# Pairwise sums of a retention head on GpSimd, with its variance, root and normed rows moved in the order of work

### Which function is being tuned?

```python
def retention_mixer(h, w_in, gn_g, gn_b, w_out, pos, state0):
    ...
    q, k, v, g = jnp.split(h @ w_in, [RET_QK, 2 * RET_QK, 2 * RET_QK + RET_V], axis=-1)
    ...
    o, state = retention_scan(q, k, v, state0)
    mu = jnp.mean(o, axis=-1, keepdims=True)
    var = jnp.mean(jnp.square(o - mu), axis=-1, keepdims=True)
    o = ((o - mu) * lax.rsqrt(var + EPS)).reshape(b, t, RET_V) * gn_g.astype(jnp.float32) + gn_b.astype(jnp.float32)
    y = (jax.nn.silu(g) * o.astype(h.dtype)) @ w_out
    return y, state
```

### What was edited?

GpSimd adds the two tiles of a head's outputs (OP) and the two tiles of its squares (OQP), in buffers that the rotary tables no longer need; mean and variance are then one product each in place of two. The variance of head h-1 is no longer before the values of head h, but inside the first gate projection of round h, after its first block (in the last round: behind the values; for the last head: at the fourth block of the output projection). On ScalarE the root of head h-1 goes behind the copies of head h's outputs and the split of a chunk; on VectorE the copy of head h's state goes ahead of the normed rows of head h-1. The last head's mean and variance use another bank. A few semaphores of the even layer are shared to free some; those lines are left out here.

```diff
@@ -234,6 +234,7 @@
         assert T + NT <= CONST["below"][0] - at_rn
         OD = SQ[:, 0:4, :].rearrange("p (u a) t -> p u a t", u=2)
         OQ = SQ[:, 4:8, :].rearrange("p (u a) t -> p u a t", u=2)
+        OP, OQP = (const_(x).rearrange("p (a n) -> p a n", a=2) for x in ("cos", "sin"))
 
         MORE = region("moe", "MORE", MRING - RING, CW)
         used["moe"] = 2 * H * T + 2 * RV
...
@@ -410,6 +411,10 @@
         def gates_in(h):
 
             return [n for n in ((2 * h + 4, 2 * h + 5) if h < 5 else (9 + h,)) if n < 2 * H]
+
+        def norm_bank(h):
+
+            return PB[6 if h == H - 1 else 5][:, 0:T]
 
         def back_bank(half, t):
 
...
@@ -639,8 +644,17 @@
                     pool.wait_ge(s_os, 2 * h + 1)
                     state_in(h + 4)
             for h in range(H):
+                if h >= 2:
+                    pool.wait_ge(s_om, h - 1)
+                    pool.wait_ge(s_ov, h - 1)
+                pool.wait_ge(s_oe, h + 1)
+                nc.gpsimd.tensor_tensor(OP[:, h % 2, :], OD[:, h % 2, 0, :], OD[:, h % 2, 1, :], ALU.add)\
+                    .then_inc(s_op, 1)
                 pool.wait_ge(s_rpe, h + 1)
                 pool.dma_start(ret_prompt[0, 0, h], RP[:, h % 2, :]).then_inc(s_rpo[h % 2], 16)
+                pool.wait_ge(s_oq, h + 1)
+                nc.gpsimd.tensor_tensor(OQP[:, h % 2, :], OQ[:, h % 2, 0, :], OQ[:, h % 2, 1, :], ALU.add)\
+                    .then_inc(s_oqp, 1)
             for i in range(2):
                 pool.wait_ge(s_rpo[i], 16 * H // 2)
 
...
@@ -1107,35 +1121,37 @@
 
             def mean(h):
 
-                pe.wait_ge(s_oe, h + 1)
-                if h >= 1:
+                pe.wait_ge(s_op, h + 1)
+                if h == H - 1:
+                    pe.wait_ge(s_gr, 2 * FT + 2 * H - 1)
+                elif h >= 1:
                     pe.wait_ge(s_ort, h)
-                for j in range(2):
-                    last = mm(PB[5][:, 0:T], const_("mean_ev"), OD[:, h % 2, j, :], start=(j == 0), stop=(j == 1))
-                last.then_inc(s_om, 1)
+                mm(norm_bank(h), const_("mean_ev"), OP[:, h % 2, :], start=True, stop=True).then_inc(s_om, 1)
 
             def variance(h):
 
-                pe.wait_ge(s_oq, h + 1)
-                for j in range(2):
-                    last = mm(PB[5][:, 0:T], const_("mean_ev"), OQ[:, h % 2, j, :], start=(j == 0), stop=(j == 1))
-                last.then_inc(s_ov, 1)
+                pe.wait_ge(s_oqp, h + 1)
+                mm(norm_bank(h), const_("mean_ev"), OQP[:, h % 2, :], start=True, stop=True).then_inc(s_ov, 1)
+
+            def variance_beside(h):
+
+                return lambda k: variance(h) if k == 1 else None
 
             scores(0)
             for h in range(H):
                 if h + 1 < H:
                     scores(h + 1)
-                if h >= 1:
+                values(h)
+                if h == H - 1:
                     variance(h - 1)
-                values(h)
                 prompt_state(h)
-                for n in gates_in(h):
-                    gate_group(n)
+                for i, n in enumerate(gates_in(h)):
+                    gate_group(n, variance_beside(h - 1) if h >= 1 and i == 0 else None)
                 mean(h)
 
             def out_ready(k):
 
-                if k == 2:
+                if k == 3:
                     variance(H - 1)
                 pe.wait_ge(s_yl, k + 1)
 
...
@@ -1532,7 +1548,7 @@
                 act.wait_ge(s_ov, h + 1)
                 if h >= 2:
                     act.wait_ge(s_on, 2 * (h - 1))
-                func(RS[:, h % 2, :], PB[5][:, 0:T], ACT.Sqrt, bias=eps).then_inc(s_ort, 1)
+                func(RS[:, h % 2, :], norm_bank(h), ACT.Sqrt, bias=eps).then_inc(s_ort, 1)
 
             def gated_high(h):
 
...
@@ -1550,11 +1566,11 @@
                     squares(h - 1)
                 if h + 1 < H:
                     decayed_keys(h + 1)
-                if h >= 1:
-                    root(h - 1)
                 outputs(h)
                 if h != 6:
                     prepare(min(C_ODD + 20 + h, C_OUTO + 2))
+                if h >= 1:
+                    root(h - 1)
                 for n in gates_in(h - 1)[1:] if h >= 1 else ():
                     gate(n)
                 if h >= 1:
...
@@ -1957,7 +1973,7 @@
 
                 dve.wait_ge(s_om, h + 1)
                 V.tensor_tensor(OD[:, h % 2], OD[:, h % 2],
-                                PB[5][:, 0:T].rearrange("p (o n) -> p o n", o=1).to_broadcast([P, 2, T]),
+                                norm_bank(h).rearrange("p (o n) -> p o n", o=1).to_broadcast([P, 2, T]),
                                 ALU.subtract).then_inc(s_od, 1)
 
             def normed(h):
...
@@ -1999,10 +2015,10 @@
                     prepare(C_OUTO + 1)
                 if h == H - 1:
                     gated_low(H - 3)
+                if h < H - 1:
+                    new_state(h)
                 if h >= 1:
                     normed(h - 1)
-                if h < H - 1:
-                    new_state(h)
                 if h >= 1 and h != H - 2:
                     gated_low(h - 1)
                 if h < H - 3:
```

More of the change, by code:

```diff
@@ L302, in build @@
         s_qrt = sem("s_qrt"); s_qn = sem("s_qn"); s_ktm = sem("s_ktm"); s_kto = sem("s_kto"); s_qs = sem("s_qs")
-        s_qse = sem("s_qse"); s_z = sem("s_z"); s_zev = sem("s_zev"); s_qb = sem("s_qb"); s_kq = sem("s_kq")
-        s_zs = sem("s_zs"); s_ln = sem("s_ln"); s_lk = sem("s_lk"); s_suf = sem("s_suf"); s_la = sem("s_la")
+        s_z = sem("s_z"); s_zev = sem("s_zev"); s_qb = sem("s_qb"); s_kq = sem("s_kq")
+        s_ln = sem("s_ln"); s_lk = sem("s_lk"); s_suf = sem("s_suf"); s_la = sem("s_la")
         s_exp = sem("s_exp"); s_a = sem("s_a"); s_av = sem("s_av"); s_zt = sem("s_zt"); s_avs = sem("s_avs")
@@ L317, in build @@
         s_sto = [sem(f"s_sto{i}") for i in range(4)]
-        s_om = sem("s_om"); s_od = sem("s_od"); s_oq = sem("s_oq"); s_ov = sem("s_ov"); s_ort = sem("s_ort")
+        s_om = sem("s_om"); s_op = sem("s_op"); s_oqp = sem("s_oqp"); s_od = sem("s_od"); s_oq = sem("s_oq"); s_ov = sem("s_ov"); s_ort = sem("s_ort")
         s_on = sem("s_on"); s_g = sem("s_g"); s_gs = sem("s_gs"); s_y = sem("s_y"); s_yh = sem("s_yh"); s_yl = sem("s_yl")
@@ L852, in scores_even @@
                 elif h == NT:
-                    pe.wait_ge(s_qse, 1)
+                    pe.wait_ge(s_uo, 3)
                 else:
@@ L1359, in _ @@
             act.wait_ge(s_qs, 1)
-            func(QS[:], PB[3][0:NS, :], ACT.Copy).then_inc(s_qse, 1)
+            func(QS[:], PB[3][0:NS, :], ACT.Copy).then_inc(s_uo, 1)
             for t in range(NT):
@@ L1376, in log_keep @@
                 if g == 1:
-                    act.wait_ge(s_zs, 1)
+                    act.wait_ge(s_kq, NS + 1)
                 func(l, Z[:, part], ACT.Abs).then_inc(s_ach, 1)
@@ L1781, in _ @@
                                    in1=param_("bias").rearrange("p (o h) -> p o h", o=1)
-                                   .to_broadcast([P, PAGES * NS, H]), op0=ALU.mult, op1=ALU.add).then_inc(s_zs, 1)
+                                   .to_broadcast([P, PAGES * NS, H]), op0=ALU.mult, op1=ALU.add).then_inc(s_kq, 1)
             below = const_("below").rearrange("p (a b n) -> p a b n", a=1, b=1)
```

### What does the profiler show before the change?

One profiled execution on the slowest core, in us unless ns is written; L12 is line 12 of the kernel. 1 busy time (PEld: TensorE's weight loads), 2 busy tenths in 40 slices (PEclk: granted clock), 3 DMA queues, 4 the chain that ended last, 5 costly groups with the idle time before them and its releaser, 6 DMA issues.

```text
span 1711.1 us, 24219 instructions
## 1 busy us (share of the span) xinstructions
PE 1649.1 (96%) x9219; PEld 1405.8 (82%) x9219; DVE 1307.4 (76%) x1149; ACT 1059.0 (62%) x937; POOL 82.4 (5%) x95
## 2 busy tenths in 40 slices
PE   7999999999999989599999999999999999999998
PEld 6967999999998889388788788788788788788785
DVE  5867266655976675588888888888888888888888
ACT  5544254444355673377877877877877877877774
POOL 2024000000011000100000000000000000000300
PEclk9979799999999999699999999999999999999999
DMA  8534169656477327399999999999999999999993
GB/s 290 184 98 126 49 234 343 223 199 218 162 256 260 122 90 268 128 333 372 349 389 367 350 396 363 354 393 362 356 390 359 361 385 356 374 375 357 374 393 143
DMA packets 237525, 492.18 MB, mean 288 GB/s; under 512 B 8765, under 2 KB 66369, under 8 KB 237200
## 3 DMA queue, kind: packets, MB, share of 16 engines
q1 hardware_dynamic: 227960, 457.08, 74.4%
q0 software_dynamic: 9504, 34.24, 6.0%
HBM read 463.82 MB, written 27.95 MB: 287 GB/s over the span
## 4 chain that ended last, share of the span: by engine, by line
PE 87%; ACT 5%; DVE 4%; issue 2%; DMA 1%; POOL 0%; ACTq 0%; SPq 0%; DVEq 0%
PE bank L676 26%; PE bank L677 25%; PE bank L678 25%; PE bank L948 1%; PE bank L1217 1%; PE bank L823 1%; ACT WH L1273 1%; DVE WL L1680 1%; ACT WH L1584 1%; PE bank L865 1%; PE bank L745 1%; ACT L1584 1%; PE bank L1186 1%; DVE WL L1665 1%; ACT moe_YE L1645 0%
## 5 line engine op out<-in xcount | busy, mean ns | idle before, releaser
L1680 DVE TENSOR_TENSOR WL<-moe_MORE,WH 128x2048 fp32r<-128x2048 f32 x192 | 439.3, 2291 | 87.4 <-ACT WH L1584 85.8
L1584 ACT ACTIVATE WH<-moe_MORE 128x2048 fp32r<-128x2048 f32 x192 | 367.4, 1917 | 154.5 <-PE bank L678 154.4
L1680 DVE TENSOR_TENSOR WL<-ring,WH 128x2048 fp32r<-128x2048 f32 x144 | 329.2, 2291 | 59.7 <-ACT WH L1584 59.7
L676 PE MATMUL bank<-WH,moe_XEH 128*128 128x512 f32 x896 | 360.6, 403 | 3.1 <-DVE moe_XEL L2097 2.2
L678 PE MATMUL bank<-WH,moe_XEL 128*128 128x512 f32 x896 | 354.9, 396 | 0.0
L677 PE MATMUL bank<-WL,moe_XEH 128*128 128x512 f32 x896 | 354.7, 396 | 0.0
L1584 ACT ACTIVATE WH<-ring 128x2048 fp32r<-128x2048 f32 x144 | 275.9, 1918 | 90.1 <-PE bank L678 90.1
L676 PE MATMUL bank<-HH,WH 128*128 128x264 f32 x960 | 278.3, 290 | 2.4 <-DVE XT L1697 1.1
L677 PE MATMUL bank<-HL,WH 128*128 128x264 f32 x960 | 273.9, 285 | 0.0
L678 PE MATMUL bank<-HH,WL 128*128 128x264 f32 x960 | 273.5, 285 | 0.0
L1665 DVE TENSOR_TENSOR WL<-ring,WH 128x2048 fp32r<-128x2048 f32 (+1 forms) x79 | 182.2, 2308 | 119.0 <-ACT WH L1273 119.0
(11 more groups left out here) (349 smaller groups left out, 1832.8 us busy)
## 6 DMA issues: line engine op xcount, KB each, us to landing
moe_MORE<-in_moe_w_gate SPq DMA_DIRECT2D x72, 1024.0 KB, 6.5
moe_MORE<-in_moe_w_up SPq DMA_DIRECT2D x72, 1024.0 KB, 6.9
ring<-in_moe_w_down SPq DMA_DIRECT2D x64, 1024.0 KB, 7.0
moe_MORE<-in_moe_w_down SPq DMA_DIRECT2D x48, 1024.0 KB, 6.1
ring<-in_moe_w_gate SPq DMA_DIRECT2D x40, 1024.0 KB, 5.6
ring<-in_moe_w_up SPq DMA_DIRECT2D x40, 1024.0 KB, 7.1
ring<-in_w_in_odd SPq DMA_DIRECT2D x24, 1024.0 KB, 5.3
ring<-in_ffn_w_gate SPq DMA_DIRECT2D x11, 1024.0 KB, 7.3
```

Of the source, the lines that this page charges most:

```text
L676: mm(out, lh, rh, start=start, stop=False)
L1584: func(WH[:, q % WRING, :], chunk(q), ACT.Copy).then_inc(s_hi, 1)
L1680: V.tensor_tensor(WL[:, q % WRING, :], chunk(q), full(WH[:, q % WRING, :]), ALU.subtract)\
```

### How long did it take before?

| | before |
|---|---|
| time, median of 3 runs | 1711.29 us (1709.31 to 1712.95) |
| the profiled execution's own time | 1712.87 us |
| its span in the profile | 1711.1 us |
| PE busy over the span | 1649.1 us (96%) |
| DVE (VectorE) busy | 1307.4 us (76%) |
| ACT (ScalarE) busy | 1059.0 us (62%) |
| POOL (GpSimd) busy | 82.4 us (5%) |
| PE / DVE / ACT busy from 600 to 620 us | 18.27 / 14.55 / 12.89 us of 20 |

### What was predicted before the run?

It took a VectorE-ScalarE loop as the bound: five rounds +6.3 us, round six about nothing, round seven +2.1, last sum of squares +0.8, shorter products -0.8, sum +8.4 us; forecast 1719.5 us, slower, range 1713 to 1724.

### Faster or slower?

Slower: a run takes 0.53% more time than it did.

The changed kernel takes 1718.3 us (median of 6 runs, 1716.48 to 1723.99) against 1710.12 us for the kernel before in the same comparison: a ratio of 1.0053, 95% interval 1.0033 to 1.0073, so 5.6 to 12.5 us slower, 9.1 us at the middle. The profiled execution of the changed kernel was its slowest, 1723.99 us with a span of 1722.2 us, so its trace shows some 2 us more loss than the middle of the interval.

A forecast was written before the change was run, and what follows sets the result against it.

The forecast's parts named there:

- The bound: In the head rounds: a VectorE-ScalarE loop, 11.75 us from centring to centring, sets the round, not the nearly full TensorE.
- TensorE's wait: Before a variance TensorE waits 0.87 us for squares; this and half the mean and variance products leave, some 1.7 us a round.
- the sums: GpSimd's adds of outputs and squares: about 0.6 us each, estimated by columns, hidden behind the gate projection.
- The net of a steady round: Later root less what is given back on the VectorE-ScalarE loop: +1.25 us in each of five rounds, +6.3 us.
- given back: On the loop: the 0.42 us state copy and mostly the 0.92 us rounded-rows wait, about 1.25 us together.
- Round six: Sixth head round: the change costs about nothing.
- Round seven: Seventh head round: +2.1 us, since the root is delayed there with less to give back.
- 0.8 us more and 0.8 us less at the ends: +0.8 us for the sum of squares ahead of the last variance; -0.8 us for shorter products at both ends.
- a sum ahead of the last variance: At the end: the output projection waits for GpSimd's sum of squares ahead of the last variance, +0.8 us.

### Why was the prediction right?

**The main cause, a root behind a split, is shown.** The kernel got 9.1 us slower because ScalarE takes the root of a head's variance only after a 1.9 us split of a weight chunk (the copy of the chunk into its rounded part), and the root is on a loop between VectorE and ScalarE that sets each round of a head. A round, from one head's centring (VectorE subtracting the mean) to the next, went from 11.75 to 13.04 us. With the root put back ahead of the split and everything else of the change kept, a round takes 11.40 us and the kernel is within its noise of the kernel before (1.0007 with the root ahead of copies and split, 1.0009 with it between them).

**The bound was read rightly.** The prediction held that TensorE, nearly full, was not what set the round, since it waited 0.87 us for the squares before each variance. Half of the mean and variance products did go: in a steady round at the same granted clock of 1.00 TensorE is now busy 10.34 us, where it was 10.89 us, and yet the round got longer. What told the bound was ScalarE, which ran without a gap up to the root, and VectorE, which waited 4.22 us for it, where it had waited 2.15 us. A round before, in the view of stretches (bounds, length, busy times of TensorE, its weight loads, VectorE, ScalarE and GpSimd, then the granted clock); that of the changed kernel stands in the second line of the last view of this section:

```profile
591.68:603.43 11.75, 10.89 (x76) 10.13 (x75) 8.65 (x15) 8.19 (x13) 0.54 (x1) 1.00 0.27 101
```

**What it held of TensorE's wait and of the sums was wrong, at no cost in a steady round.** The wait was to leave TensorE, and the sums, about 0.6 us each, were to hide behind the gate projection. A sum took 0.74 us, and TensorE waited 1.11 us inside that projection for the sum of squares, with the variance behind the projection's second block; with a wait for VectorE its idle time in a round grew from 0.86 to 2.70 us. But the variance was done at 595.6 us and ScalarE came to the root at 598.25 us, so this wait was covered.

**The net of a steady round was right: +1.25 us forecast, +1.29 us measured.** Forecast was a root 2.5 us later; centring to reciprocal went from 3.71 to 6.11 us, 2.40 us more. Forecast as given back was 1.25 us, by VectorE's copy of a head's state, moved into idle time, and its shorter wait for the gated rows that ScalarE rounds; from the reciprocal to the subtraction of the rounded rows it went from 4.81 to 3.63 us, 1.18 us less. Of these 1.18 us no run tried the state copy by itself. The prediction did not say that the copies would be free: it charged 0.6 us of copies and 1.9 us of split alike, but the run with the copies alone in front of the root has the same round as the run with nothing in front of it, because the wait for the rounded rows covers them.

**The last rounds were under-priced.** Round six was to cost nothing and cost 0.97 us, because a sum of squares on GpSimd took 2.57 instead of 0.74 us beside VectorE's 2.28 us remainder of a chunk, and the root waited for it: without the sums that round took 8.11 us instead of 9.54 us. Round seven was to cost 2.1 us and cost 3.43 us, with or without the sums (11.39 us for 7.96 us). In it the squares start 1.83 us after the centring, where it was 0.78 us (ScalarE is still busy with the head before and with a gate); this 1.05 us was not in the sum.

**That the sum came so near is in part luck.** The rounds were to cost 8.4 us (6.3 + 0 + 2.1), and 0.8 us more and 0.8 us less at the ends were to cancel. In the trace the rounds cost 11.2 us (6.8 + 1.0 + 3.4), the first centring came 2.0 us earlier, and the stretch behind the last centring was 1.9 us longer. How much of the 2.0 us belongs to the change is open: the first centring came anywhere from 565.9 to 567.4 us in three kernels that are alike up to it. The trace is that of the slowest execution, 11.1 us of span above before; the middle of the runs, at 9.1 us, happens to lie nearer to the 8.4 us of the sum than the rounds of that trace do.

**The end of the stretch went by another wait than the one named.** The prediction charged 0.8 us for a sum ahead of the last variance, for which the output projection would wait. The projection began at 648.09 us, after TensorE had idled 3.63 us for the copy of the last head's state, which VectorE makes behind a reciprocal and so behind a late root; it then did not wait for the last variance at all. Its first 27 matmuls took 6.10 us, at a granted clock of 0.50 (1.2 GHz). In the run with the root put back ahead of copies and split the same 27 took 3.45 us at 1.00, and TensorE then waited 1.23 us for the last sum, where the kernel before waited 0.60 us for the last squares. The changed kernel first, then that run, then the kernel before:

```profile
648.09 0.59 PE L690 MATMUL bank<-odd_YH,WH 128*128 128x264 f32 x1 [3.63 <-DVE odd_RP L1970]
648.47 0.42 PE L691 MATMUL bank<-odd_YL,WH 128*128 128x264 f32 x1
...
654.19 0.34 PE L690 MATMUL bank<-odd_YH,WH 128*128 128x264 f32 x1
...
655.36 0.61 PE L1134 MATMUL bank<-C 128*128 128x264 f32 x2
...
648.00:654.00 6.00, 5.91 (x27) 5.91 (x28) 5.30 (x9) 1.47 (x3) 2.61 (x2) 0.50 0.06 22
...
638.27 0.39 PE L690 MATMUL bank<-odd_YH,WH 128*128 128x264 f32 x1
...
641.72 0.29 PE L690 MATMUL bank<-odd_YH,WH 128*128 128x264 f32 x1
...
644.22 0.71 PE L1134 MATMUL bank<-C 128*128 128x264 f32 x2 [1.23 <-POOL C L656]
...
642.71 1.16 PE L1121 MATMUL bank<-SQ,C 128*128 128x264 f32 x4 [0.60 <-ACT SQ L1528]
```

Before, the projection began at 638.87 us. So a sum ahead of the last variance does cost where the root is early, 0.63 us; in the changed kernel the clock took its place. By these lines the clock costs some 2.65 us at the end against that run, and the missing wait gives 1.23 us of it back: an estimate of 1.4 us net. It follows from TensorE's idling for the late root, and no run tried it by itself.

**GpSimd's sums brought nothing here.** The changed kernel without them, with two products each again, took 1718.57 us, against 1718.3 us with them. With the root put back ahead of copies and split, the rest of the change gains 0.35 us in each of four rounds and loses 0.65, 0.57 and 1.85 us in rounds one, six and seven: +0.07% (-0.03% to +0.17%). Halved products on an engine that waits were no gain; the 0.35 us may as well be the 0.42 us state copy that left the loop, which no run separates from the sums.

**TensorE's clock was no cause in the first five rounds.** In the changed kernel the granted clock was 0.87 in the second round and 1.00 in the next two, and all three took 13.04 us. Its fifth round took 10.83 us at 0.68, and in the kernel without the sums 10.83 us at 1.00 (view of stretches; the last line is of the kernel without the sums):

```profile
579.61:592.65 13.04, 11.79 (x70) 10.86 (x70) 8.71 (x16) 8.28 (x13) 2.00 (x3) 0.87 0.27 92
592.65:605.69 13.04, 10.34 (x71) 9.35 (x70) 8.70 (x15) 8.28 (x13) 2.00 (x3) 1.00 0.30 91
605.69:618.73 13.04, 10.29 (x70) 9.33 (x70) 8.70 (x15) 8.28 (x13) 2.01 (x3) 1.00 0.29 92
618.73:629.56 10.83, 9.59 (x45) 8.76 (x46) 6.50 (x14) 8.27 (x13) 1.98 (x3) 0.68 0.35 109
...
619.32:630.15 10.83, 8.95 (x55) 8.04 (x56) 6.49 (x14) 8.28 (x13) 0.54 (x1) 1.00 0.36 110
```

### What carries over to other kernels?

In a software pipeline, find the loop by following one item from its start to the same instruction of the next item and writing down which waits remain; if the nearly full engine waits in it, its work is not the price. Moving an instruction behind others of its engine costs their time less the waits that the loop already had downstream: 0.6 us of copies vanished in a wait of 0.9 us here, and of the 1.9 us of splitting behind them only the 0.3 us that were left of that wait. Move work that nobody on the loop waits for (here the split) to the far side of the instruction that they do wait for.

### What did the runs show of the hardware?

An add of two 128 x 264 tiles on GpSimd took 0.73 to 0.77 us in 14 of the changed kernel's 16 adds, but 2.57 and 2.05 us where it started 0.3 and 0.85 us behind a VectorE subtraction of two SBUF tensors of 128 x 2048 (2.28 us); it then ended 0.6 us after that subtraction, as if it had started when VectorE was done, and the subtraction was not longer than elsewhere. This agrees with the Trainium skill, SBUF — State Buffer, section "Who interferes with whom": the second SBUF input of a VectorE instruction comes through a read interface shared with GpSimd, the sharing is an exclusive lock, and the order of issue decides which of the two is blocked.

TensorE's lower clock can get onto a loop that TensorE does not set. In the kernel before with only the root moved behind copies and split (1748.64 us), TensorE idled 3.31 us before the variance, the variance then took 2.13 us instead of 1.16 us at a granted clock of 0.50, and with the outputs behind it such a round took 17.50 us, where the first, at 1.00, took 15.29 us. In the changed kernel, where ScalarE finds the outputs ready, a round at 0.87 was as long as the next at 1.00.
